# Each 2 MB expert transfer as two transfers of 64 partitions

**Trace summary.** One profiled execution on the slowest core, in us unless ns is written; L12 is line 12 of the kernel. 1 busy time (PEld: TensorE's weight loads), 2 busy tenths in 40 slices (PEclk: granted clock), 3 DMA queues, 4 the chain that ended last, 5 costly groups with the idle time before them and its releaser, 6 DMA issues.

```text
span 1571.2 us, 43549 instructions
## 1 busy us (share of the span) xinstructions
PE 1456.9 (93%) x19314; PEld 1090.3 (69%) x19314; DVE 370.2 (24%) x1004; ACT 159.8 (10%) x374; POOL 136.9 (9%) x230
## 2 busy tenths in 40 slices
PE   4998999999999788699999989999989999999995
PEld 2886778888888677666557757767766766765553
DVE  2824240102020642411111111111111111113333
ACT  2103111111111311100000000000000000000001
POOL 0000040430400000000000000000000000000000
PEclk9999999999999899799999999999999999999997
DMA  9946577656536615448999999999999999999950
GB/s 384 394 145 257 211 294 266 239 192 247 210 133 249 268 48 202 173 161 318 425 426 412 426 425 411 418 427 423 416 426 418 416 426 416 415 424 377 380 250 28
DMA packets 43766, 493.84 MB, mean 314 GB/s; under 512 B 4848, under 2 KB 5104, under 8 KB 5232
## 3 DMA queue, kind: packets, MB, share of 16 engines
q1 hardware_dynamic: 41040, 475.02, 73.9%
q10 hardware_dynamic: 2592, 16.73, 2.6%
HBM read 478.10 MB, written 13.63 MB: 313 GB/s over the span
## 4 chain that ended last, share of the span: by engine, by line
PE 82%; DMA 11%; DVE 4%; issue 1%; ACT 1%; POOLq 0%; POOL 0%; ACTq 0%; DVEq 0%; SPq 0%
PE PS L726 29%; PE PS L432 20%; PE PS L735 14%; DMA ring<-in_expert_stream 10%; PE PS L591 5%; PE PS L410 3%; PE PS L400 1%; PE PS L744 1%; DVE arena L1027 1%; PE PS L417 1%; PE PS L706 1%; DMA arena<-in_positions 1%; PE PS L640 1%; PE PS L558 1%; PE PS L465 1%
## 5 line engine op out<-in xcount | busy, mean ns | idle before, releaser
L726 PE MATMUL PS<-ring,arena 128*32 128x256 f32 x7040 | 404.8, 380 | 26.2 <-DMA ring<-in_expert_stream 14.8
L726 PEld LDWEIGHTS PS<-ring,arena 128*32 128x32 f32 x7040 | 257.0, 110 | 153.1 <-issue 21.1
L432 PE MATMUL PS<-arena,ring 128*128 128x256 f32 x1408 | 315.9, 385 | 2.0 <-DVE arena L1069 1.3
L432 PEld LDWEIGHTS PS<-arena,ring 128*128 128x128 f32 x1408 | 269.9, 193 | 44.7 <-issue 6.2
L735 PE MATMUL PS<-ring,arena 128*32 128x256 f32 x4928 | 297.0, 379 | 0.8 <-DVE consts L1027 0.8
L735 PEld LDWEIGHTS PS<-ring,arena 128*32 128x32 f32 x4928 | 183.0, 110 | 84.1 <-issue 1.4
L726 PE MATMUL PS<-arena 128*32 128x256 f32 x2816 | 161.7, 379 | 10.7 <-DMA ring<-in_expert_stream 5.4
L1027 DVE TENSOR_TENSOR stat<-stat,PS 128x128 f32<-128x128 f32 x154 | 44.4, 288 | 509.6 <-ACT stat L986 509.6
L1027 DVE TENSOR_TENSOR arena<-arena,PS 128x256 f32 (+1 forms) x123 | 55.3, 449 | 394.4 <-PE PS L432 256.4
L726 PEld LDWEIGHTS PS<-arena 128*32 128x32 f32 x2816 | 105.7, 110 | 58.6 <-issue 9.2
L1530 POOL COPY arena<-arena 128x256 f32 x153 | 61.6, 403 | 813.4 <-PE PS L726 764.8
(11 more groups left out here) (182 smaller groups left out, 654.2 us busy)
## 6 DMA issues: line engine op xcount, KB each, us to landing
ring<-in_expert_stream SPq DMA_DIRECT2D x136, 2048.0 KB, 19.2
ring<-in_dense_stream SPq DMA_DIRECT2D x105, 1024.0 KB, 6.2
arena<-in_expert_stream SPq DMA_DIRECT2D x32, 2048.0 KB, 23.4
ssm_scratch<-arena ACTq DMA_DIRECT2D x12, 1024.0 KB, 4.4
ring<-ssm_scratch SPq DMA_DIRECT2D x12, 1024.0 KB, 16.9
arena<-in_xt ACTq DMA_DIRECT2D x1, 1024.0 KB, 13.7
arena<-in_ssm_small ACTq DMA_DIRECT2D x1, 1024.0 KB, 21.4
out_t<-arena ACTq DMA_DIRECT2D x1, 1024.0 KB, 3.9
```

Source lines behind the costliest of these rows:

```text
L432: mm = pe.matmul(PS[:, bank, j * T:(j + 1) * T], w[:, c, j * P:(j + 1) * P], moving[:, c, :], start=(c == 0), stop=(c == NC - 1))
L726: mm = pe.matmul(PS[32 * q:32 * q + 32, 0, 0:256], hbuf[:, c * BLK:(c + 1) * BLK], w[:, q * 256:(q + 1) * 256], start=(c == 0), stop=(c == ...
```

**Starting point.**

- median of 3 runs: 1577.76 us (1575.16 to 1578.33)
- profiled execution: 1573.05 us, span 1571.2 us
- TensorE matmul busy: 1456.9 us (93%)
- VectorE, ScalarE, GpSimd busy: 370.2, 159.8, 136.9 us
- bytes moved: 493.84 MB, mean 314 GB/s
- chain that ended last, by engine: PE 82%, DMA 11%, DVE 4%
- largest DMA part of the chain: expert stream into the ring, 10%

**Computes.**

```python
probs = jax.nn.softmax((hf @ router_w + router_b), axis=-1)
top_p, top_i = lax.top_k(probs, 2)
top_p = top_p / jnp.sum(top_p, axis=-1, keepdims=True)
gates = jnp.sum(jax.nn.one_hot(top_i, 8) * top_p[..., None], axis=1)
for e in range(8):                       # width of an expert: 3584
    out = out + gates[:, e:e + 1] * ((silu(hf @ w_gate[e]) * (hf @ w_up[e])) @ w_down[e])
```

**Change tried.** Each expert transfer is issued as two, for partitions 0 to 63 and 64 to 127 of the same slot and the same source block. Both raise the slot's semaphore by 16, so the count that TensorE waits for grows by 32 for each use of a slot. Order, slots, bytes and the length of a partition's row stay.

```diff
             dense_uses = sum(m % RING == 2 * s for m in range(PRE)) if s < RING // 2 else 0
-            return pair_sem(n), 16 * (dense_uses + sum(PAIR_PLAN[m][0] == s for m in range(n + 1)))
+            return pair_sem(n), 16 * (dense_uses + 2 * sum(PAIR_PLAN[m][0] == s for m in range(n + 1)))
...
             def load_pair(n):
-                sp.dma_start(pair_slot(n), expert_in[n]).then_inc(pair_sem(n), 16)
+                for rows in (slice(0, 64), slice(64, P)):
+                    sp.dma_start(pair_slot(n)[rows], expert_in[n][rows]).then_inc(pair_sem(n), 16)
```

**Estimate beforehand.** The prediction took the DMA engines to limit the expert stage. Full halving adds 161 x 5.02 = 808 us to 1578 us, 2381 us; three quarters of that loss, 610 us, gives about 2190 us, range 1620 to 2380.

**Outcome.** The edit cost 44.3% of the run time.

The kernel with the change takes 2279.6 us (2255.88 to 2288.74), against 1578.05 us before in the same comparison: ratio 1.4426, 95% interval 1.4307 to 1.4545, so 702 us slower. The profiled execution took 2288.74 us, with a span of 2286.9 us. Some kernels further down ran twice, with one execution over 1.5% above the other, a slow one; there the faster is named and compared.

The account below looks back on a forecast made before the run.

Parts of the forecast that it names:

- two transfers to the two halves don't run side by side: Expert transfers: cited from the Trainium skill, with partitions 0 to 63 reaching only 8 of 16 ports; no row showed it.
- The expert stage is bound by transfers: Last 900 us: DMA share 0.98 to 1.02, TensorE idle 5.6 us in 120, so rate changes reach the end nearly in full.
- More issues, landings and smaller transfers cost nothing: Expert stage: 161 added issues of about 0.33 us on a mostly waiting engine, and 1 MB transfers, cost nothing.
- A transfer up to twice as long, as half of the ways in are open: Expert transfers into 64 partitions: up to 10.04 us instead of 5.02; full halving costs 808 us, giving 2381 us.
- Engines drift apart and win back a quarter of the loss: Expert stage: some engines write the lower half, others the upper; three quarters of the loss stays, 610 us, about 2190 us.
- a bound of 808 us: Expert stage: full halving of the ways in, 161 x 5.02 us, giving 2381 us.
- the 161 that the sum counted: Expert stage: 161 transfers, each losing up to 5.02 us, or 3.8 us with three quarters of the loss.
- The way to no change, engines that spread over both halves by themselves from a deep queue: Expert stage: several queued transfers spread engines, rate stays 418 GB/s, time 1578 us; chance of within 0.2%: 0.16.

**Why the prediction was right, and where it was off.**

**Main cause.** The change is 44% slower since 64 partitions that lie in one half (0 to 63 or 64 to 127) offer the 16 DMA engines only half as many ways in (ports through which they write) as all 128: two engines share one, and a 16 KB packet takes 1216 ns at the median instead of 611. The number that shows it: with one 1 MB transfer per 2 MB block, the other half of the weights left out, packets take 611 ns at the median into partitions 32 to 95 and 1279 ns into 0 to 63. With the same transfers into 36 to 99, four partitions further on, two engines alone are slow, 1202 to 1236 ns a packet in a stretch where they work by themselves, and 70% of all packets stay near 611 ns. These runs read other rows of the source too, and none held the rows and moved the partitions alone; the kernel before reads the same rows, into all 128 partitions, at 611 ns. The Trainium skill's page "SBUF — State Buffer", section "Door 1: The DMA port swizzle", lists 8 ports for partitions 0 to 63 and the other 8 for 64 to 127. By that list 32 to 95 reach all 16, and these packets agree. That two transfers to the two halves don't run side by side, which the prediction gives as this section's, stands on the same page of the Trainium skill under "Can I just issue two DMAs to hit both halves?"; the trace agrees, with 216 GB/s for the two where one transfer of all 128 partitions has 421.

**The expert stage is bound by transfers: right.** Before, the DMA share is about 1 at 421 GB/s and TensorE idles 5.6 us in 120. After, the share is 1.01 at 216 GB/s and TensorE idles 40 us in 120. Nearly the whole change of the rate reached the end: 702 us of the 757 us that 161 transfers of 2 MB make at 4.7 us each.

**More issues, landings and smaller transfers cost nothing: right but for a little.** With the same number of transfers, cut along the row so that each keeps all 128 partitions, the kernel took 1587.53 us, ratio 1.0059 (1.0025 to 1.0093). With a third transfer per block, 0 to 63, 64 to 95 and 96 to 127, it took 2272.4 us (2242.26 to 2302.55), as with two.

**A transfer up to twice as long, as half of the ways in are open: right in mechanism.** 2 MB take 2.097 MB / 216 GB/s = 9.7 us after the change and 5.02 us before, 4.7 us more, with 10.04 us as the forecast bound.

**Engines drift apart and win back a quarter of the loss: this step failed.** The forecast took three quarters of a bound of 808 us, 610 us, and 702 us were measured, 87% of it. The quarter came from no row; it was a guess. The runs show drift without the gain: in the changed kernel the packets that end the engines' parts of a transfer lie, taken 16 at a time, within 1.8 us from 1150 to 1200 us and within 4.0 us from 1400 to 1450 us, at 216 and 219 GB/s, and the rate from 2100 to 2200 us is 223 GB/s, so a few per cent came back at most. With eight engines held back once by 2.6 us the rate stayed at 216 GB/s and the time at 2265.44 us (2235.72 to 2295.17). What kept the loss under the bound was something else: 702 / 4.7 is 149 transfers' worth and not the 161 that the sum counted. At the start of the stage, from 680 to 720 us, the DMA share is only 0.72, and the transfers there aren't what the end waits for; that and the slow gain in rate are the likely home of the other twelve, which no run took apart. The point forecast of 2190 us was 90 us low; the range of 1620 to 2380 us held the time.

**The way to no change, engines that spread over both halves by themselves from a deep queue: did not happen.** The queue got deeper (landing 56.7 us after the issue instead of 19.9), and the packets took 1216 ns. Why the drift that there is doesn't part the engines that share a way in is open. So is why a middle transfer of 32 to 95, fast when it is alone, makes so little when transfers of partitions 0 to 31 and 96 to 127 stand around it: 2185.55 us at 232 GB/s, where full rate for the middle part would have given about 1925 us.

**What to carry to other kernels.**

In a stage that is bound by transfers, if a large transfer has to be cut, cut it along the row and keep all 128 partitions in each part: that cost 0.6% here, and the cut at partition 64 cost 44%. A DMA share of 1 at half the usual GB/s, with packets of the same size, was the sign here of engines that share a way in; look at the time of one packet, as a share near 1 alone says only that the engines are occupied. If only 64 partitions are to be written, the ones in the middle went in at full rate here, when no other kind of transfer stood beside them.

**What the runs showed of the hardware that was not expected.**

- A 64-partition transfer isn't slow in itself: into 32 to 95 it landed 6.4 us after its issue at the median, into 0 to 63 after 13.5 us, both 1 MB (from 1160 to 1280 us).
- Two engines that share a way in hold up the whole transfer: with 36 to 99 the median landing is 20.0 us, and in one stretch of 21 us on end two engines work alone at 22 to 38 GB/s, though the other 14 have done their parts. The kernel took 1572.07 us, against 1545.68 us with 32 to 95, each run once.
- With 0 to 63 and half of the weights left out the kernel took 1714.66 us where 1550 to 1590 us were expected. TensorE stopped 43 times for over 0.8 us from 750 to 1500 us, and 42 of the stops ended 1.2 to 2.2 us after a packet of the queue that the profile names "instruction", 100.9 us in all; the kernel before has 2 of 13.
- Eight transfers of 16 partitions per block run at 151 GB/s early in the stage and at 219 GB/s late, with the same transfers throughout.
- Eight engines that were busy elsewhere for 2.6 us, once, changed the rate neither up nor down (218 GB/s ahead of it, 216 behind it), and the drift that the changed kernel has by itself gave 216 to 219 GB/s.
